# Denser sample steps and per-tile keys on the FFN input in an eight-core hybrid decoder step

## What was changed

Two rates grow, which changes where the 64 steps fall and nothing in them. The copies out of `norm6_b` write a key of their own tile, and the groups of P7 read the keys of the token tiles that their columns touch; the key of the whole tensor is written by tile 0 alone. In the first `up`, the transposes of tile 8 and those of tile 9 each come one group earlier; the first group of their token range, `a_grp(ba, bak, 0, 2)`, stays where it was.

```diff
-SR_G, SR_V, SR_C, SR_A = 0.34, 0.34, 0.28, 0.27
+SR_G, SR_V, SR_C, SR_A = 0.34, 0.34, 0.30, 0.30
...
             tt(n2T[:, half * 8:half * 8 + 8, i0:i0 + n], pview, gview, ALU.mult,
-               [PSB(bank), "cst"], ["n2T"])
+               [PSB(bank), "cst"], [("n2T", k)] + (["n2T"] if k == 0 else []))
...
+    def n2k(t0, tn):
+        return ["n2T"] + [("n2T", k) for k, (n, _, _, i0) in enumerate(TILES6) if i0 < t0 + tn and t0 < i0 + n]
+
     def a_grp(blk, rk, j, i, nb=8):
         t0, tn = NTA[i]
         bank = bank_of(nb)
-        group(bank, blk, rk, j, 16, None, n2T, ["n2T"], t0, tn)
+        group(bank, blk, rk, j, 16, None, n2T, n2k(t0, tn), t0, tn)
...
             a_grp(ba, bak, 0, 0, 6)
+            norm6_b(8)
             a_grp(ba, bak, 1, 0, 6)
-            norm6_b(8)
             a_grp(ba, bak, 0, 1, 6)
+            norm6_b(9)
             a_grp(ba, bak, 1, 1, 6)
-            norm6_b(9)
             a_grp(ba, bak, 0, 2)
             a_grp(ba, bak, 1, 2)
...
-                group(bank, bg, bgk, j, 16, None, n2T, ["n2T"], t0, tn)
+                group(bank, bg, bgk, j, 16, None, n2T, n2k(t0, tn), t0, tn)
```

## What the kernel has to compute

```python
n = rmsnorm(x, norm_mix_g)
cb, cc, ch, q, k, v, g, a_lr, gate_a, gate_b = jnp.split(n @ w_in, SPLIT_POINTS, axis=-1)
uc, conv_new = causal_dwconv(cc * ch, conv_prev, conv_mix_w)
y_a = (cb * uc) @ w_conv_out
# gated linear attention: 4 heads, per head a state of 256 x 512 (a running one per sequence)
o, S = gla_chunked(q, k, v, logg, gla_prev, chunk)
y_b = (rmsnorm(o, gla_norm_g) * jax.nn.silu(g)) @ w_gla_out
h = x + (jax.nn.sigmoid(gate_a) * y_a + jax.nn.sigmoid(gate_b) * y_b) @ w_o
n2 = rmsnorm(h, norm_ffn_g)                       # the FFN input
a, gt = jnp.split(n2 @ w_ffn_up, 2, axis=-1)
gc, ffn_new = causal_dwconv(gt, ffn_prev, ffn_conv_w)
y = rmsnorm(h + (jax.nn.silu(gc + ffn_conv_b) * a) @ w_ffn_down, final_norm_g)
```

## The kernel as it stood

| what | before |
|---|---|
| time, median of 3 runs | 2830.89 us (2829.79 to 2832.49) |
| the profiled execution's own time | 2854.49 us |
| its span on the slowest core (core 2) | 2853.0 us |
| span of the other cores | 2817.8 to 2847.7 us |
| TensorE matmul busy | 2618.0 us (92%) |
| weight load busy | 1401.4 us (49%) |
| VectorE / ScalarE busy | 968.6 us (34%) / 701.5 us (25%) |
| chain that ended last | TensorE 85%, VectorE 5%, ScalarE 3%, DMA 3%, issue 3% |
| granted TensorE clock, cores 0 to 7 | 0.969, 0.967, 0.958, 0.958, 0.973, 0.969, 0.973, 0.973 |

### Profiler output for the unedited kernel

How to read it: one execution, slowest core, us unless ns; L and a number is a source line. 1 busy time by engine, 2 the same in 40 slices (tenths; PEclk the granted TensorE clock), 3 DMA queues, 4 the chain that set the end, 5 groups by cost and what they waited for, 6 DMA issues and landing times.

```text
span 2853.0 us, 38450 instructions; the slowest of 8 cores (2817.8 to 2853.0 us)
## 1 busy us (share of the span) xinstructions
PE 2618.0 (92%) x14552; PEld 1401.4 (49%) x14552; DVE 968.6 (34%) x1642; ACT 701.5 (25%) x1313; POOL 155.9 (5%) x293
## 2 busy tenths in 40 slices
PE   3889998988887999998999998999999999999882
PEld 1344544444444555554555445555455545545430
DVE  3453114242425444322211224334234323433323
ACT  2443043433323111221011133221022102202221
POOL 0000000000000000000000000000000000000000
PEclk9778899999999999998999999999999999999996
DMA  7160234443533666677444533443444344335323
GB/s 185 32 164 15 47 61 94 111 104 82 126 91 72 165 142 160 145 160 201 67 68 67 124 60 56 68 70 56 76 74 67 58 78 78 55 62 87 62 52 118
DMA packets 86509, 260.97 MB, mean 91 GB/s; under 512 B 8020, under 2 KB 9684, under 8 KB 82854
## 3 DMA queue, kind: packets, MB, share of 16 engines
q0 software_dynamic: 41616, 148.98, 32.8%
q1 hardware_dynamic: 44712, 109.53, 11.3%
HBM read 361.45 MB, written 45.99 MB: 143 GB/s over the span
## 4 chain that ended last, share of the span: by engine, by line
PE 85%; DVE 5%; ACT 3%; DMA 3%; issue 3%; SPq 0%; DVEq 0%; ACTq 0%; POOL 0%; POOLq 0%
PE ps L335 83%; PE ps L338 1%; DVE a_og L361 1%; DMA y<-a_z 1%; DMA a_xb<-xp 1%; DMA a_S<-sgla 1%; DVE a_z L361 1%; DVE a_npT L351 0%; ACT a_Sbf L348 0%; DMA ring<-wflat 0%; DVE a_nT L351 0%; ACT a_xno L348 0%; ACT a_Ap L348 0%; DVE a_z L351 0%; DVE a_Bp L633 0%
## 5 line engine op out<-in xcount | busy, mean ns | idle before, releaser
L335 PE MATMUL ps<-a_nT,ring 128*128 128x385 bf16 (+4 forms) x4224 | 728.5, 334 | 0.1
L335 PE MATMUL ps<-a_n2T,ring 128*128 128x384 bf16 (+1 forms) x4224 | 692.5, 326 | 7.5 <-DVE a_gte L365 2.5
L335 PEld LDWEIGHTS ps<-a_nT,ring 128*128 128x128 bf16 x4224 | 419.9, 100 | 300.2 <-issue 14.4
L335 PEld LDWEIGHTS ps<-a_n2T,ring 128*128 128x128 bf16 x4224 | 410.6, 97 | 288.6 <-issue 11.4
L335 PE MATMUL ps<-ring,a_actb 128*128 128x512 bf16 x1584 | 348.0, 383 | 22.8 <-DMA ring<-wflat 11.7
L376 POOL DMA_DIRECT2D ring<-wflat x288 | 155.1, 539 | 2594.9 <-PE ps L335 1543.5
L335 PEld LDWEIGHTS ps<-ring,a_actb 128*128 128x128 bf16 x1584 | 156.1, 99 | 213.7 <-issue 30.8
L351 DVE TENSOR_TENSOR a_z<-a_z,ps 128x512 f32<-128x512 f32 x180 | 122.5, 687 | 300.2 <-PE ps L335 294.1
L361 DVE SCALAR_TENSOR_TENSOR a_S<-a_S,a_dls,ps 128x512 f32<-128x512 f32 x128 | 95.5, 746 | 270.5 <-PE ps L335 251.8
L355 DVE TENSOR_SCALAR a_gc<-a_gte,sb_sb_cst 128x1024 f32<-128x1024 f32 x88 | 45.9, 521 | 381.9 <-ACT a_gte L348 377.2
L348 ACT ACTIVATE a_a_sb<-ps 128x384 bf16<-128x384 f32 x132 | 64.5, 488 | 366.9 <-PE ps L335 363.0
(11 more groups left out here) (138 smaller groups left out, 1760.2 us busy)
## 6 DMA issues: line engine op xcount, KB each, us to landing
ring<-wflat POOLq DMA_DIRECT2D x280, 512.0 KB, 5.9
a_S<-sgla SPq DMA_DIRECT2D x64, 512.0 KB, 5.6
o_glas<-a_S SPq DMA_DIRECT2D x64, 512.0 KB, 3.5
a_xb<-xo SPq DMA_DIRECT2D x9, 1024.0 KB, 7.4
a_z<-xo SPq DMA_DIRECT2D x9, 1024.0 KB, 13.6
y<-a_z SPq DMA_DIRECT2D x18, 512.0 KB, 2.8
a_xb<-xp SPq DMA_DIRECT2D x8, 1024.0 KB, 15.4
o_glap<-a_U SPq DMA_DIRECT2D x4, 512.0 KB, 2.8
```

The lines of the kernel that those rows point to most:

```text
L335: P.op("pe", lambda e: e.matmul(out, lhsT=lhsT, rhs=rhs, start=start, stop=stop), reads=r, writes=w)
```

## Expected

TensorE was taken to bound the kernel (85% of the chain that ended last). Savings of 9.5 + 7.5 + 3.5 = 20.5 us, less about 0.5, gave 2811 us, range 2804 to 2821.

## Timing with the edit

The edit saved 0.74% of the run time.

| what | before | after |
|---|---|---|
| time, median | 2830.34 us (2828.53 to 2832.49) | 2810.11 us of four (2808.49, 2809.06, 2811.17, 3141.05) |
| ratio after to before, 95% interval | | 0.9926 (0.9907 to 0.9946) |
| profiled execution, span of its slowest core | 2854.49, 2853.0 us | 2808.49, 2806.9 us |
| TensorE matmul busy | 2618.0 us | 2579.1 us |
| granted clock, mean of a core | 0.958 to 0.973 | 0.975 to 0.979 |

The kernel became about 20 us faster: 20.2 by the medians, 21.3 by the median of the three shorter executions of after (2809.06), 15 to 26 by the interval. Some executions of any of these kernels, 3141.05 us of after among them, are longer because one die is granted a lower clock; the ratios leave them out, and where a profile holds one, cores of the other die are read.

What follows compares the result with a forecast made beforehand.

Steps and rivals of the forecast that it cites:

- Counting the steps: P3 to P5: old rates emit 61 of the 64 sample steps, new rates 64.76, so all 64 fall between groups.
- the store: End of P5: second and third leftover steps stand still because load, store and cast of a state have nothing to hide behind.
- the first place: End of P5: three sample steps in a row; pauses of 5.16 and 4.31 us go, 9.5 us saved.
- some of the slow clock: TensorE after the idle stretches: 1.8 + 1.7 + 1.7 us lost to a lower granted clock, 3 to 4 us counted back.
- a wait that might come back: Place not named: about 0.5 us taken off the saving for a wait that may reappear.
- The slow clock behind the last step's output: End of P5: the 2.80 us wait for the last step's normalised output remains and brings a slow stretch of its own.
- The FFN input: Second place: three groups' waits of 2.51, 2.43 and 2.54 us for a tile's copy go, another 7.5 us saved.
- both places: The steps at the end of P5 (9.5 us) and the three groups waiting for tile copies (7.5 us).
- The strongest way to the slower side: Around P5's end: state traffic, residual loads and weight ring meet, TensorE waits 33 us for weights, 2843 us; slower 0.02.

## Afterwards

### Why the prediction was right

**The cause, outright.** The kernel went from 2830.3 to 2810.1 us (ratio 0.9926, 0.9907 to 0.9946) because TensorE, the engine that bounds it, lost two sets of idle waits and part of the slow clock behind them: the pauses of steps left over at the end of P5, and three waits of 2.5 us for tiles of the FFN input, two of them for tiles that the waiting group did not read. With the rates alone the ratio was 0.9956, with the keys and moved transposes alone 0.9957; each shortened its own stretch as the whole change did, 717.3 us for 726.8 in one and 366.3 for 377.3 in the other, and left the other stretch without a gain.

**Counting the steps: right.** The forecast was that the old rates emit 61 of 64 steps, the new ones all. With the new rates no step waits for its state at the end of P5. With a rate that emits 58, the stretch from P4 to P6 took 743.5 us, 16.7 more than before; with a rate raised in P4 alone so that all 64 fit, it took 717.2, as with the change. The price lies in having no groups between the steps while a state is loaded (4.58 and 7.23 us in two of them) and cast (1.06 us). The forecast named the store beside them; with six steps left over, only one load of four waited for a store to land.

**The size of the first place: right within 1 us, by terms that partly cancel.** The forecast took off two pauses of 5.16 and 4.31 us, read on the slowest core, some of the slow clock, and 0.5 us for a wait that might come back; the stretch lost 9.3 us. On core 7 the pauses were 5.53 and 3.59 us, 9.1 together. The two steps behind the pauses had run at half speed, 1.01 us where 0.59 is usual for a pair of matmuls, some 1.7 us in all, which also came back. Against it, other waits grew by 1.9 us: the one for the last step's output from 2.80 to 3.22, one for VectorE at the start of P5 from 0.66 to 1.73, and two small ones in P4 by 0.4 together. This gives 9.1 + 1.7 - 1.9 = 8.9 us beside 9.3 measured; 0.4 us is not accounted for. The slow clock behind the last step's output did not come back: the groups behind it had 0.88 over 15 us before, and from that wait on it is 0.91 over 18 after, as the forecast said, since that wait stays.

**The FFN input: right in mechanism, and in size but for the clock.** Three waits of 2.51, 2.43 and 2.54 us, 7.5 in all, were to go, and none is left. The stretch lost 11.0 us, so the clock behind the waits was worth 3.5 us here; the matmuls on the FFN input bear it out, 4224 of them taking 689.2 us where the same 4224 took 692.5. The forecast set 3 to 4 for both places together; with the 1.7 of the first place it is 5.2. That term was too small by some 1.7 us, and the waits that grew, 1.9 us where 0.5 was set, took 1.4 of it back. That the sum came within 2 us of the time is luck in these two terms.

**What each half of the FFN change does.** With the keys alone the first two waits went and the third, 2.47 us, stayed, the stretch from P6 to the first down matmul being 370.5 us, for 377.3 before. With the transposes moved alone all three stayed, the stretch being 375.8 and the ratio 0.9983 (0.9961 to 1.0005). The keys do the work; the move adds the last 4.2 us (370.5 - 366.3), and only because the group that it puts behind the transposes no longer waits for them. The copies of the last tile end about 0.2 us before their reader is due, so the third wait is hidden with hardly any margin.

**The strongest way to the slower side: did not happen.** It was that state traffic, residual loads and weights would meet after P5. The DMA engines are as full there as before (share 1.01 over 15 us for 0.97), but TensorE is busy for all of those 15 us: no wait for weights stands there.

### What to carry to other kernels

When small steps are strewn between large ones by a rate, count how many are emitted before the strewing ends: each one left over beyond the first loads its state in the open, here about 5 us (9.3 for two, 16.7 more for three more), and the two settings that left none did equally well (717.3 and 717.2 us). A key that stands for a whole tensor makes every reader wait for its last writer; split it along the readers' pieces first, and only then move the producer one group ahead, for the move without the split gained nothing that the times can tell. Price an idle wait of the matmul engine at more than its length, since the granted clock may fall behind it: here waits of 7.5 us cost 11.0.

### What the runs showed of the hardware that was not expected

The same three waits of 2.4 to 2.5 us cost different amounts of clock according to where they fell. Beyond their own 7.4 to 7.5 us, the stretch from P6 to the first down matmul was longer than without them by 3.5 us before, by 5.0 with the rates alone (378.8 - 366.3 - 7.5), and by 2.1 with the transposes moved alone (375.8 - 366.3 - 7.4). The busy time of the 4224 matmuls on the FFN input goes the same way: 692.5, 693.6 and 690.8 us, beside 689.2 without the waits. So does the granted clock in windows from P6 into P7; first with the rates alone, then with the moves alone, columns: stretch, us, busy of PE, PEld, DVE, ACT, POOL, PEclk, DMA share, GB/s.

```profile
1700.00:1707.00 7.00, 6.85 (x35) 3.76 (x36) 0.07 (x2) 2.90 (x4) 1.06 (x2) 0.77 0.56 84
1707.00:1720.00 13.00, 8.69 (x65) 5.20 (x62) 4.50 (x4) 1.47 (x3) 0.53 (x1) 0.87 0.69 116
1720.00:1730.00 10.00, 9.34 (x49) 5.23 (x50) 0.49 (x2) 0.98 (x2) 0.53 (x1) 0.83 0.01 2
```

```profile
1700.00:1707.00 7.00, 4.94 (x43) 2.87 (x40) 5.75 (x7) 5.05 (x8) 0.53 (x1) 1.00 0.16 18
1707.00:1722.00 15.00, 9.91 (x80) 6.46 (x80) 5.19 (x7) 3.88 (x6) 1.58 (x3) 1.00 0.63 104
1722.00:1735.00 13.00, 12.78 (x69) 7.24 (x70) 0.17 (x2) 1.84 (x4) 0.53 (x1) 0.87 0.28 47
```

With the rates alone the clock is down after each of the three waits; with the moves alone only after the third. What sets this is left open; no run here shows it. So a difference of a microsecond says little about a small edit where such waits stand.

The two levels themselves are plain in the steps left over, with the keys and moves alone: behind a pause of 5.95 us a pair of matmuls of 512 columns takes 0.81 us (1296.67 to 1297.48) at a granted clock of 0.50, in full flow 0.43 (1289.70 to 1290.13) at 1.00. The Trainium skill, in "TensorE: Matmul & The Clock Gate", Part 1 on the clock gate, gives TensorE two states of 1.2 and 2.4 GHz, the slow one being that of an idle engine; the trace agrees, 0.81 being 1.9 times 0.43.
